# Three MLPs on one core: the third block of the first product by seven quarter products, token sums one slot earlier

**Profiler page.** One profiled execution on the slowest core, in us unless ns is written; L12 is line 12 of the kernel. 1 busy time (PEld: TensorE's weight loads), 2 busy tenths in 40 slices (PEclk: granted clock), 3 DMA queues, 4 the chain that ended last, 5 costly groups with the idle time before them and its releaser, 6 DMA issues.

```text
span 1944.2 us, 29462 instructions
## 1 busy us (share of the span) xinstructions
PE 1909.9 (98%) x12038; PEld 1620.3 (83%) x12038; DVE 1367.4 (70%) x1894; ACT 910.2 (47%) x1362; POOL 252.2 (13%) x323
## 2 busy tenths in 40 slices
PE   9999999999999999999999999999999999999997
PEld 7877889999888866678899898887788788999996
DVE  5448587777775778857776776778875467777774
ACT  4227443433442778845333334666653345433432
POOL 3300000000003127610000000075200300000001
PEclk9999999999999999999999999999999999999999
DMA  6320232232234430012233233221133132232231
GB/s 205 108 87 2 87 105 91 87 112 106 87 109 151 147 114 2 2 57 96 87 109 109 87 108 110 92 87 55 66 130 130 44 108 87 89 115 101 87 111 64
DMA packets 29872, 181.36 MB, mean 93 GB/s; under 512 B 4720, under 2 KB 5744, under 8 KB 9264
## 3 DMA queue, kind: packets, MB, share of 16 engines
q1 hardware_dynamic: 26928, 172.16, 25.9%
q0 software_dynamic: 1952, 6.03, 1.1%
q10 hardware_dynamic: 864, 1.36, 0.2%
HBM read 172.72 MB, written 2.10 MB: 90 GB/s over the span
## 4 chain that ended last, share of the span: by engine, by line
PE 92%; DVE 4%; ACT 1%; issue 1%; POOL 0%; DMA 0%; DVEq 0%; ACTq 0%; POOLq 0%
PE ps L558 28%; PE ps L559 28%; PE ps L560 28%; PE ps L1933 2%; PE ps L1110 1%; PE ps L1891 1%; PE ps L1174 1%; PE ps L1150 1%; DVE f_probs L1709 1%; DVE n_probs L2039 1%; PE ps L1880 0%; PE ps L1332 0%; PE ps L1930 0%; PE ps L382 0%; DMA w_raw<-in_wstream 0%
## 5 line engine op out<-in xcount | busy, mean ns | idle before, releaser
L558 PE MATMUL ps<-o_hi,w_hi 128*128 128x512 f32 x1024 | 401.2, 392 | 0.0
L559 PE MATMUL ps<-o_lo,w_hi 128*128 128x512 f32 x1024 | 398.9, 390 | 0.0
L560 PE MATMUL ps<-o_hi,w_lo 128*128 128x512 f32 x1024 | 398.5, 389 | 0.0
L527 ACT ACTIVATE w_hi<-w_raw 128x2048 fp32r<-128x2048 f32 x109 | 208.7, 1914 | 274.7 <-PE ps L560 272.3
L558 PE MATMUL ps<-h_hi,w_hi 128*128 128x512 f32 (+2 forms) x896 | 318.1, 355 | 2.7 <-DVE w_lo L544 1.0
L560 PE MATMUL ps<-h_hi,w_lo 128*128 128x512 f32 (+2 forms) x896 | 315.7, 352 | 0.0
L559 PE MATMUL ps<-h_lo,w_hi 128*128 128x512 f32 (+2 forms) x896 | 315.6, 352 | 0.0
L544 DVE TENSOR_TENSOR w_lo<-w_raw,w_hi 128x2048 fp32r<-128x2048 f32 x109 | 255.5, 2344 | 62.0 <-ACT w_hi L527 61.8
L558 PEld LDWEIGHTS ps<-o_hi,w_hi 128*128 128x128 f32 x1024 | 192.3, 188 | 40.5 <-issue 1.5
L560 PEld LDWEIGHTS ps<-o_hi,w_lo 128*128 128x128 f32 x1024 | 192.2, 188 | 40.3
L559 PEld LDWEIGHTS ps<-o_lo,w_hi 128*128 128x128 f32 x1024 | 192.4, 188 | 38.4 <-issue 0.5
(11 more groups left out here) (359 smaller groups left out, 3561.9 us busy)
## 6 DMA issues: line engine op xcount, KB each, us to landing
w_raw<-in_wstream SPq DMA_DIRECT2D x159, 1024.0 KB, 4.8
x_res<-in_xT SPq DMA_DIRECT2D x4, 512.0 KB, 5.3
e_cmp<-kv_nat POOLq DMA_DIRECT2D x8, 128.0 KB, 5.7
k_slc<-kv_nat POOLq DMA_DIRECT2D x8, 128.0 KB, 5.0
k_win<-kv_nat POOLq DMA_DIRECT2D x8, 128.0 KB, 8.2
mem_in<-in_memT POOLq DMA_DIRECT2D x1, 1024.0 KB, 5.0
out_T<-x_res SPq DMA_DIRECT2D x4, 256.0 KB, 3.2
out_T<-x_res ACTq DMA_DIRECT2D x4, 256.0 KB, 2.6
```

Source lines behind the costliest of these rows:

```text
L527: act.activation(w_hi[:, par, :, :], w_raw[:, par, :, :], ACT.Copy).then_inc(hi_ready, 1)
L558: pe.matmul(o, l_hi, r_hi, start=first, stop=False)
L559: pe.matmul(o, l_hi, r_lo, start=False, stop=False)
L560: return pe.matmul(o, l_lo, r_hi, start=False, stop=last)
```

**Old kernel.**

| what | before |
|---|---|
| time, median of 3 (range) | 1946.05 us (1946.03 to 1946.82) |
| the profiled execution: time, span | 1945.98 us, 1944.2 us |
| mean granted TensorE clock | 0.998 |
| busy share PE, DVE, ACT | 98%, 70%, 47% |
| share of the chain that ended last: PE, DVE, ACT | 92%, 4%, 1% |
| first MLP, token difference (DVE L1046) | 249.50 to 250.72 us |
| gain on the difference (ACT L934, four) | 1.69 us, starts at 254.80 us |
| square and high part of a hidden block (ACT L905, L908) | 1.04 and 1.06 us |
| three token sums in the third MLP (DVE L1054) | last of them starts at 1614.3 us |

**Task.**

```python
def rms_norm(x, g):
    xf = x.astype(jnp.float32)
    y = xf * lax.rsqrt(jnp.mean(xf * xf, axis=-1, keepdims=True) + NORM_EPS)
    return (y * g.astype(jnp.float32)).astype(x.dtype)

def sqrelu_mlp(x, w1, w2):
    h = jax.nn.relu(x @ w1)
    return (h * h) @ w2

h = h + sqrelu_mlp(rms_norm(h, norm_gain[layer, 1]), mlp_w1[layer], mlp_w2[layer])
```

**Modification.** One more block of each MLP (slot 2) is computed by seven quarter products. The token work moves up by one slot: the gain from slot 1 to slot 0, the three sums and the high and low parts to slot 1. On VectorE the sums stand ahead of the weight sums of slot 2, and the low parts behind them; on ScalarE the high parts stand ahead of the hidden block and of the rounding of the weight sums. Slots, weight blocks and output slots are where they were.

```diff
--- before.py
+++ after.py
@@ -777,11 +777,12 @@
 
 
         SLOTS = 32
-        PLAIN = 3
+        PLAIN = 2
         SEVENS = 16 - PLAIN
-        HIDDEN = {slot: slot for slot in range(PLAIN)}
-        HIDDEN.update({PLAIN + 1 + 2 * n: PLAIN + n for n in range(SEVENS)})
-        OUTPUT = {PLAIN + 2 * v: v for v in range(SEVENS)}
+        LEAD, PAIRED = 3, 13
+        HIDDEN = {slot: slot for slot in range(LEAD)}
+        HIDDEN.update({LEAD + 1 + 2 * n: LEAD + n for n in range(PAIRED)})
+        OUTPUT = {LEAD + 2 * v: v for v in range(PAIRED)}
         LATE = {SLOTS - 3 + n: parts for n, parts in enumerate(LATE_PARTS)}
 
         def seven(slot):
@@ -947,18 +948,17 @@
                     scalar_split(act, blk + 1, (blk + 1) % 2, (blk + 1) // 2)
                 if slot == 0:
                     scalar_root(act, name)
+                    gained()
                 if slot == 4 and following == "final2":
                     act.preload_act_table_set("natural_log_exp_and_others")
+                if slot == 1:
+                    tokens_high()
                 if slot - 1 in HIDDEN:
                     hidden(slot - 1)
                 if seven(slot + 1):
                     sums(slot + 1)
                 if seven(slot):
                     copy_product(slot)
-                if slot == 1:
-                    gained()
-                if slot == 2:
-                    tokens_high()
                 if slot >= SLOTS - 2:
                     for t in range(4 * (slot - SLOTS + 2), 4 * (slot - SLOTS + 2) + 4):
                         scalar_tile(act, following, t, final=late_free_at(m, t))
@@ -1068,6 +1068,8 @@
                     late_output(late)
                 if late > 0:
                     vector_tile(dve, following, late - 1, splits=False)
+                if slot == 1:
+                    token_sums()
                 if seven(slot + 1):
                     sums_and_lows(slot + 1)
                 elif blk + 1 < NBLK:
@@ -1075,12 +1077,10 @@
                 if slot == 0:
                     vector_root(dve, name)
                     token_difference()
+                if slot == 1:
+                    tokens_low()
                 if slot - 1 in HIDDEN:
                     hidden_low(slot - 1)
-                if slot == 1:
-                    token_sums()
-                if slot == 2:
-                    tokens_low()
                 if seven(slot):
                     add_products(slot)
                 elif slot in HIDDEN:
```

**Outcome.** The kernel now needs 1.3% more time.

| | before | after |
|---|---|---|
| time, median (range) | 1946.10 us (1946.03 to 1946.82, 4 runs) | 1971.16 us (1969.95 to 1972.03, 4 runs) |
| ratio, 95% interval | | 1.0128 [1.0116, 1.014] |
| profiled execution: time, span | 1945.98 us, 1944.2 us | 1972.03 us, 1970.2 us |
| mean granted TensorE clock | 0.998 | 0.992 |
| chain that ended last: PE, DVE, ACT | 92%, 4%, 1% | 88%, 7%, 3% |

A forecast was written before the change was run, and what follows sets the result against it. The prediction took TensorE to bound the kernel. Three MLPs losing 6.5 us each, 19.5 us, gave 1965.5 us; 5.5 us for a lower clock behind the gaps made 1971 us, range 1963 to 1981 us.

The forecast's parts named there:

- the clock's part: Matmuls behind TensorE's gap in slot 2 partly run at half speed: 5.5 us for three MLPs, between nothing and 21.6.
- The saving by seven quarter products: Each MLP's third block, slot 2, on TensorE: about 0.8 us saved, 2.4 us in all, if nothing waits.
- The end of the low token parts: VectorE, behind the low parts of the weight sums: low token parts take 4.5 us and end at 271.9 us.
- The gap: TensorE in slot 2, wanting the low token parts from 264.6 us: idle for about 7.3 us.
- The forecast's way to the other side: VectorE's and ScalarE's work overlaps better, token parts arrive in time, only the saving is left: 1943.6 us.
- The loss without the clock: Slot 2 ends at 279.1 instead of 272.6 us: 6.5 us lost per MLP, 19.5 us for three, 1965.5 us.
- The delay neither grows behind slot 2 nor is won back: Slot 3's hidden parts and split are ready by about 278 us, so slot 2's 6.5 us loss stays unchanged.

**Why the prediction was right.**

The changed kernel took 1971.16 us, where 1971 us had been forecast (1963 to 1981).

**The main cause.** In slot 2 of each MLP, TensorE has to wait for the low parts of the token sums, which VectorE makes last: behind the weight sums, whose low parts wait in turn for ScalarE, while VectorE sits idle for 3.1 us. TensorE stood for 6.9 us in each of the three MLPs, 20.7 us in all. Moving nothing but these two subtractions on VectorE, from behind the low parts of the weight sums to ahead of them, brought the kernel from 1971.2 to 1951.9 us, so this order makes 19.2 us of the 25.1 us lost. Of the 25.1 us, about 5.8 come from TensorE's low clock behind these waits: with useless matmuls put into them, all else kept, the kernel took 1965.35 us. They are not on top of the 19.2 us: with the better order the gaps are 1.5 and 0.6 us, the granted clock stays at 1.00, and the clock's part is gone as well.

**The saving by seven quarter products, 0.8 us for each block: right, and far too small to matter.** A matmul of 256 columns takes 0.12 us and one of 512 columns 0.227 us, so 84 of the first cost 10.1 us and 48 of the second 10.9 us. Fewer columns are streamed (21,504 against 24,576, 12.5% less), but the time falls by only 7%: the 256 further columns of the wide matmul take 0.107 us, so of the 0.120 us of the narrow one about 13 ns don't depend on its columns, and 84 matmuls pay them where 48 did. Three blocks save 2.4 us.

**The end of the low token parts, forecast at 271.9 us: 271.6.** The chain was added up from single durations of the trace before: gain to 252.5, three sums to 257.6, high parts to 261.4, hidden block to 263.5, rounding of the weight sums to 265.6, their low parts to 267.4, low token parts 4.5 us more. Each came within 0.5 us (the rounding ended at 265.3, the low parts of the weight sums at 267.2). The gap was 6.9 us where 7.3 had been forecast. The forecast's way to the other side, ScalarE and VectorE overlapping better than added up, gave back only 0.3 us.

**The loss without the clock, forecast at 6.5 us for each MLP, 19.5 in all: 19.4.** The kernel whose gap was filled with useless matmuls, and whose clock stayed high, measures just this term: 1965.35 against 1945.97 us.

**The clock's part, put at 5.5 us between nothing and 21.6: 5.8, give or take about 1.** The granted clock was 0.50 behind each gap, for 3.8, 6.1 and 5.5 us of work, and a matmul of 256 columns took 0.2135 us there. That agrees with the Trainium skill, "TensorE: Matmul & The Clock Gate", section "Wait — 56ns, not 53.3ns?", by which matmuls of N columns follow each other every N ÷ 1.2 GHz while the array is cold. The forecast took half speed to double the time; it was 1.8 times (0.2135 against 0.120 us), so even with all sixty matmuls behind each gap slow the cost would have been 3 x 60 x 0.0935 = 16.8 us, and not 21.6. It had no row from which to tell how many would be slow (16, 27 and 24 were) and could have been several us off: that the size came out, and with it a total within 0.2 us, was luck.

**The delay neither grows behind slot 2 nor is won back, as slot 3's inputs would be ready by about 278 us: right, but a second wait stood close behind the first.** VectorE ended the second hidden block at 277.5 us, where the kernel before started slot 3 at 272.6. TensorE found it ready only because it came late itself, at 280.7 us (at 279.0 with the gap filled). With slot 2 made free of the token parts (the plain token halves multiplied in their place, all other work kept), the kernel still took 1967.8 us: TensorE waited 1.1 us for the weight sums and 4.3 us at slot 3. So the forecast wait was the first of a row of waits, all for VectorE. Removing one wait gives little while VectorE's order is kept; and with the better order TensorE still waits 2.1 us in each MLP and the kernel is 5.9 us slower than before, VectorE having no idle time left from 257.7 to 273.2 us. Whether a third order would do better was not tried. The early block costs VectorE 6.9 us for weight sums where a plain block's split took 2.3 us, in a stretch that also has to hold 9.5 us of sums and low parts of the tokens.

**That the token move itself isn't at fault** was measured: token work one slot earlier with slot 2 left plain took 1946.06 us, no different from before.

**What to carry to other kernels.**

When a cheaper form of a product needs more preparation by another engine, add up that engine's work between the last free moment and the first use; a saving of 0.8 us on TensorE was set against 4.6 us more for VectorE ahead of the block, on top of the token work. Write down for each engine the order and the releaser of every operation in the slots that change: an operation that nobody else holds up should not stand behind one that waits, and here that order alone was worth 19 us, the clock's part included. Once a gap on TensorE is found, ask also for the granted clock behind it, and before removing one wait, look when the next inputs are ready.

**What had not been expected of the hardware.**

- The slow stretch behind gaps of the same length (6.9 us each) lasted 3.8, 6.1 and 5.5 us of work in the three MLPs. What decides between them was not tried.
- Behind a gap of 4.3 us the granted clock was 0.50 as well (a matmul of 512 columns took 0.43 us, for 4.6 us); with gaps of 1.5 and 0.6 us, the restarts 2.3 us apart, it stayed at 1.00.
- The first matmul of 256 columns behind a gap takes longer on the chain: 0.58 us at the low clock, and 0.39 us at the high clock behind 1.5 or 0.6 us of waiting, where 0.12 us is usual. That makes a short wait cost about 0.3 us more than the wait shows (0.39 - 0.12 us).
